# S5 output weights as three matmul operands, and a projection product on GpSimd

### What is the reference?

```python
lam_bar = jnp.exp(lam * dt)
b_bar = ((lam_bar - 1.0) / lam)[:, :, None] * b_c
bu = lax.complex(jnp.einsum('blgc,gpc->blgp', ug, jnp.real(b_bar)),
                 jnp.einsum('blgc,gpc->blgp', ug, jnp.imag(b_bar)))
_, states = lax.associative_scan(combine, (a, bu), axis=1)
y = (jnp.einsum('blgp,gcp->blgc', jnp.real(states), c_re.astype(f32))
     - jnp.einsum('blgp,gcp->blgc', jnp.imag(states), c_im.astype(f32)))
y = y.reshape(bsz, seq, D_MODEL) + d_skip.astype(f32) * u32
```

### What was edited?

The two imaginary-side products of the output weights are no longer subtracted from each other on GpSimd. They stay apart as parts 1 and 2 of a tile with three parts, and TensorE multiplies both with the imaginary operand; only part 0 is summed. The second product of the projection moves from VectorE to GpSimd, with both its buffers doubled. The signs of the imaginary parts are turned, so that sums and differences change places. Some tiles move in SBUF, and GpSimd waits for the second last octet's outputs but one (`y_mm`) before it splits the first dense weights.

```diff
-SETUP_X, SETUP_MS = 28, 32
+SETUP_X, SETUP_MS = 29, 32
+        forms = ((0, 0), (1, 1), (1, 2))
...
             def weights_mul(o, parts=range(3)):
-                wait(pool, w_done, 2 * o)
-                factors = ((c_sum, l_re), (PR("c_re"), l_dif), (PR("c_im"), l_sum))
+                wait(pool, y_mm, o - 2)
+                factors = ((PR("c_im"), l_sum), (PR("c_re"), l_dif), (c_sum, l_re))
...
-                for ri, (a, b) in enumerate(((0, 2), (1, 0))):
-                    tt(w_ri[o % 3][:, ri, :, 1:]..., w_mul[:, a, :, 1:]..., w_mul[:, b, :, 1:]..., sub)
+                to, third = (w_parts[o % 3][:, i, :, 1:].rearrange("p g j c -> p g (j c)") for i in (0, 2))
+                tt(to, to, third, add).then_inc(w_done, 1)
...
-            def project_im(o):
+            def project(o):
                 wait(pool, p_done, 2 * o - 2)
-                tt(k_im[:, o % 2], ... b_re ..., ... x_dif ..., mul).then_inc(k_part, 1)
+                for t, b, x in ((k_both, "b_im", x_sum), (k_im, "b_re", x_dif)):
+                    tt(t[:, o % 2], ... b ..., ... x ..., mul).then_inc(k_part, 1)
...
+            for w in w_parts:
+                nc.gpsimd.memset(w[:, 2, :, 0], 0.0).then_inc(zeroed, 1)
...
-            weights_mul(0, (0,))
+            weights_mul(0, (2,))
             wait(pool, setup_v, SETUP_X)
-            project_im(0)
-            project_im(1)
-            weights_mul(0, (1, 2))
+            project(0)
+            weights_mul(0, (0, 1))
+            project(1)
             weights_sum(0)
...
-            wait(pool, w_done, 2 * NO)
+            wait(pool, w_done, NO)
+            wait(pool, y_mm, NO - 2)
...
-            link(tt(x_dif[:], x_im[:], xre_ps, sub))
+            link(tt(x_dif[:], xre_ps, x_im[:], sub))
+            link(tt(x_sum[:], xre_ps, x_im[:], add))
             assert count[0] == SETUP_X
-            link(tt(xsum_ps, xre_ps, x_im[:], add))
...
-                tt(k_both[:], ... b_im ..., xsum_ps..., mul).then_inc(p_part, 1)
...
             def lags(o):
-                    for ri in range(2):
+                    for ri, part in forms:
                         for half, r in enumerate(halves):
                             mm(ps[r, 2, ...], p_0[:, ri, ...],
-                               w_ri[o % 3][:, ri, 2 * half + g2, 0:J, :]...
+                               w_parts[o % 3][:, part, 2 * half + g2, 0:J, :]...
...
             def outputs(o):
-                    for ri in range(2):
+                    for ri, part in forms:
                         for g in (g2, g2 + 1):
                             for e in range(2):
                                 last = mm(out_of(g, e), st[r, q, ri, g, 0:NK],
-                                          w_ri[o % 3][r, ri, g, 1:J + 1, :]...
+                                          w_parts[o % 3][r, part, g, 1:J + 1, :]...
```

More of the change, by code:

```diff
@@ L120 @@
 H_MLP = (KT, KT + OUT_TILES + KT + KT)
-SETUP_ARG, SETUP_EXP, SETUP_PH, SETUP_INV, SETUP_L, SETUP_X, SETUP_MS = 3, 2, 6, 9, 15, 28, 32
+SETUP_ARG, SETUP_EXP, SETUP_PH, SETUP_INV, SETUP_L, SETUP_X, SETUP_MS = 3, 2, 6, 9, 15, 29, 32
 SETUP_LAG0, SETUP_R8, SETUP_TURN, SETUP_RSTD = 3, 6, 10, 11
@@ L149, in build @@
         sb("h_first", [P, H_FIRST, L], where=before)
-        w_2 = sb("w_2", [P, 2, OGP, J + 1, C], where=before)
+        c_sum = sb("c_sum", [P, GP * C], where=before)
         before.close()
@@ L157, in build @@
         sb("slots_hi", [P, 2, D], where=early)
-        w_mul = sb("w_mul", [P, 3, OGP, J + 1, C], where=early)
+        w_2 = sb("w_2", [P, 3, OGP, J + 1, C], where=early)
         turn_k = sb("turn_k", [8, L], where=early)
         turn_t = sb("turn_t", [8, L], where=early)
-        sb("slots_lo", [P, 4 * D - 3 * OGP * (J + 1) * C - 2 * L], where=early)
+        sb("slots_lo", [P, 4 * D - 3 * OGP * (J + 1) * C - 3 * L], where=early)
         k_im = sb("k_im", [P, 2, OGP, J, C], where=early)
-        k_both = sb("k_both", [P, OGP, J, C], where=early)
+        k_both = sb("k_both", [P, 2, OGP, J, C], where=early)
         rs = sb("rs", [P, 2, OGP, NK], where=early)
@@ L202, in build @@
         prm = sb("prm", [P, N_PRM], where=s5)
-        c_sum = sb("c_sum", [P, GP * C], where=s5)
         cosk = sb("cosk", [P, GP, NK], where=s5)
@@ L210, in build @@
         x_dif = sb("x_dif", [P, GP, J], where=s5)
+        x_sum = sb("x_sum", [P, GP, J], where=s5)
         rstd_u = sb("rstd_u", [P, 2, NK], where=s5)
@@ L214, in build @@
         p_ri = sb("p_ri", [P, 2, 2, OGP, J, C], where=s5)
-        w_0 = sb("w_0", [P, 2, OGP, J + 1, C], where=s5)
-        w_1 = sb("w_1", [P, 2, OGP, J + 1, C], where=s5)
+        w_0 = sb("w_0", [P, 3, OGP, J + 1, C], where=s5)
+        w_1 = sb("w_1", [P, 3, OGP, J + 1, C], where=s5)
         v_ri = sb("v_ri", [P, 2, 2, OGP, P], where=s5)
@@ L223, in build @@
         s5.close()
-        w_ri, k_out = (w_0, w_1, w_2), (k_even, k_odd)
+        w_parts, k_out = (w_0, w_1, w_2), (k_even, k_odd)
+        forms = ((0, 0), (1, 1), (1, 2))
         b_sum = prm[:, PRM["g"][0]:PRM["g"][1]]
@@ L327, in build @@
         tanh_ps = ps[:, 4, 288:352].rearrange("p (n g) -> p n g", g=GP)
-        xsum_ps, xre_ps = (ps[:, 5, a:a + GP * J].rearrange("p (g n) -> p g n", n=J) for a in (0, 256))
+        xre_ps = ps[:, 5, 256:256 + GP * J].rearrange("p (g n) -> p g n", n=J)
         ident, ones = C_("ident"), C_("ones")
@@ L455, in weights_mul @@
             def weights_mul(o, parts=range(3)):
-                wait(pool, w_done, 2 * o)
-                factors = ((c_sum, l_re), (PR("c_re"), l_dif), (PR("c_im"), l_sum))
+                wait(pool, y_mm, o - 2)
+                factors = ((PR("c_im"), l_sum), (PR("c_re"), l_dif), (c_sum, l_re))
                 for i in parts:
                     c, l = factors[i]
-                    tt(w_mul[:, i, :, 1:], octet(c, o).unsqueeze(2).to_broadcast([P, OGP, J, C]),
+                    tt(w_parts[o % 3][:, i, :, 1:], octet(c, o).unsqueeze(2).to_broadcast([P, OGP, J, C]),
                        l[:, pairs_of(o), 1:].unsqueeze(3).to_broadcast([P, OGP, J, C]), mul).then_inc(w_part, 1)
@@ L465, in weights_sum @@
                 pool.wait_ge(w_part, 3 * o + 3)
-                wait(pool, y_mm, o - 2)
-                for ri, (a, b) in enumerate(((0, 2), (1, 0))):
-                    tt(w_ri[o % 3][:, ri, :, 1:].rearrange("p g j c -> p g (j c)"),
-                       w_mul[:, a, :, 1:].rearrange("p g j c -> p g (j c)"),
-                       w_mul[:, b, :, 1:].rearrange("p g j c -> p g (j c)"), sub).then_inc(w_done, 1)
-            def project_im(o):
+                to, third = (w_parts[o % 3][:, i, :, 1:].rearrange("p g j c -> p g (j c)") for i in (0, 2))
+                tt(to, to, third, add).then_inc(w_done, 1)
+            def project(o):
                 wait(pool, p_done, 2 * o - 2)
-                tt(k_im[:, o % 2], octet(PR("b_re"), o).unsqueeze(2).to_broadcast([P, OGP, J, C]),
-                   x_dif[:, pairs_of(o), :].unsqueeze(3).to_broadcast([P, OGP, J, C]), mul).then_inc(k_part, 1)
+                for t, b, x in ((k_both, "b_im", x_sum), (k_im, "b_re", x_dif)):
+                    tt(t[:, o % 2], octet(PR(b), o).unsqueeze(2).to_broadcast([P, OGP, J, C]),
+                       x[:, pairs_of(o), :].unsqueeze(3).to_broadcast([P, OGP, J, C]), mul).then_inc(k_part, 1)
             def inputs(o):
@@ L518, in _ @@
             nc.gpsimd.tensor_scalar(minus[:], ident, -1.0, 0.0, mul, add).then_inc(negated, 1)
-            project_im(2)
+            project(2)
             weights_mul(2)
@@ L523, in _ @@
             for o in range(3, NO):
-                project_im(o)
+                project(o)
                 weights_mul(o)
@@ L576, in lag0_weights @@
                 for ri, c in enumerate(("c_re", "c_im")):
-                    act_fn(w_ri[o % 3][:, ri, :, 0, :], octet(PR(c), o), ACT.Copy, scale=1.0 - 2.0 * ri).then_inc(w_lag0, 1)
+                    act_fn(w_parts[o % 3][:, ri, :, 0, :], octet(PR(c), o), ACT.Copy).then_inc(w_lag0, 1)
             a.wait_ge(setup_a, SETUP_R8)
@@ L925, in _ @@
             link(tt(l_re[:], cos_l[:], mag_ps, mul))
-            link(tt(l_sum[:], l_re[:], lim_ps, add))
-            link(tt(l_dif[:], l_re[:], lim_ps, sub))
+            link(stt(l_sum[:], l_re[:], -1.0, lim_ps, mul, sub))
+            link(tt(l_dif[:], lim_ps, l_re[:], sub))
             assert count[0] == SETUP_L
@@ L971, in project_mul @@
                    xre_ps[:, pairs_of(o), :].unsqueeze(3).to_broadcast([P, OGP, J, C]), mul).then_inc(p_part, 1)
-                tt(k_both[:], octet(PR("b_im"), o).unsqueeze(2).to_broadcast([P, OGP, J, C]),
-                   xsum_ps[:, pairs_of(o), :].unsqueeze(3).to_broadcast([P, OGP, J, C]), mul).then_inc(p_part, 1)
             def project_sum(o):
                 q = o % 2
-                v.wait_ge(p_part, 2 * o + 2)
-                v.wait_ge(k_part, o + 1)
+                v.wait_ge(p_part, o + 1)
+                v.wait_ge(k_part, 2 * o + 2)
```

(25 more changed lines are left out.)

### What did one profiled run look like?

How to read it: one execution, slowest core, us unless ns; L and a number is a source line. 1 busy time by engine, 2 the same in 40 slices (tenths; PEclk the granted TensorE clock), 3 DMA queues, 4 the chain that set the end, 5 groups by cost and what they waited for, 6 DMA issues and landing times.

```text
span 1022.2 us, 16652 instructions
## 1 busy us (share of the span) xinstructions
PE 996.6 (97%) x5850; PEld 821.8 (80%) x5850; DVE 822.5 (80%) x1155; ACT 484.9 (47%) x880; POOL 274.5 (27%) x232
## 2 busy tenths in 40 slices
PE   9789999999999999999999999999999999999996
PEld 4677888888888888888888776888888888888886
DVE  7994488698898988986895777889898898989845
ACT  7763323455354444543421878555455354444421
POOL 8995887400000000030967240010000000001150
PEclk9899999999999999999999999999999999999998
DMA  6124333222412223230333110232322412234012
GB/s 255 35 41 136 125 113 134 83 83 83 161 65 103 95 110 124 82 123 1 103 118 122 55 42 21 85 123 102 104 83 82 157 69 103 90 113 147 21 42 83
DMA packets 31877, 97.53 MB, mean 95 GB/s; under 512 B 10696, under 2 KB 13256, under 8 KB 27984
## 3 DMA queue, kind: packets, MB, share of 16 engines
q1 hardware_dynamic: 31824, 96.83, 27.4%
HBM read 92.36 MB, written 2.10 MB: 92 GB/s over the span
## 4 chain that ended last, share of the span: by engine, by line
PE 84%; DVE 6%; ACT 4%; issue 2%; SPq 1%; POOL 1%; DMA 1%; POOLq 0%; DVEq 0%; ACTq 0%
PE ps L1754 17%; PE ps L1757 9%; PE ps L1775 8%; PE ps L1776 8%; PE ps L1777 8%; PE ps L1714 6%; PE ps L1716 6%; PE ps L1715 6%; PE ps L1660 2%; PE ps L1662 2%; PE ps L1661 2%; DVE act L1076 2%; SPq L390 1%; PE ps L1947 1%; PE ps L1922 1%
## 5 line engine op out<-in xcount | busy, mean ns | idle before, releaser
L451 POOL TENSOR_TENSOR gate_sb<-gate_sb 128x1 f32<-128x1 f32 x52 | 18.4, 355 | 713.6 <-DMA raw<-panels_in 502.1
L1776 PE MATMUL ps<-hid,w_hi 128*128 128x512 f32 x384 | 150.5, 392 | 0.0
L1775 PE MATMUL ps<-hid,w_hi 128*128 128x512 f32 x384 | 150.4, 392 | 0.0
L1777 PE MATMUL ps<-hid,w_lo 128*128 128x512 f32 x384 | 149.6, 390 | 0.0
L703 ACT ACTIVATE s_hi<-w_raw 128x1024 fp32r<-128x1024 f32 (+1 forms) x104 | 87.8, 845 | 99.7 <-PE ps L1757 94.1
L540 POOL TENSOR_TENSOR w_lo<-raw,w_hi 128x1024 fp32r<-128x1024 f32 x52 | 130.2, 2505 | 4.3
L1754 PE MATMUL ps<-hid,s_hi 128*128 128x512 f32 x448 | 121.3, 392 | 0.7 <-ACT acc L767 0.7
L1714 PE MATMUL ps<-hid,w_hi 128*128 128x512 f32 x304 | 120.3, 396 | 0.0
L1715 PE MATMUL ps<-hid,w_hi 128*128 128x512 f32 x304 | 118.6, 390 | 0.0
L1716 PE MATMUL ps<-hid,w_lo 128*128 128x512 f32 x304 | 118.4, 390 | 0.0
L1186 DVE TENSOR_TENSOR s_lo<-w_raw,s_hi 128x1024 fp32r<-128x1024 f32 (+1 forms) x104 | 101.9, 990 | 17.7 <-ACT s_hi L703 10.1
(11 more groups left out here) (274 smaller groups left out, 2043.9 us busy)
## 6 DMA issues: line engine op xcount, KB each, us to landing
raw<-panels_in SPq DMA_DIRECT2D x108, 512.0 KB, 3.3
w_raw<-pairs_in SPq DMA_DIRECT2D x28, 1024.0 KB, 5.5
xy<-xu_in SPq DMA_DIRECT2D x4, 512.0 KB, 7.5
out<-h SPq DMA_DIRECT2D x8, 256.0 KB, 2.1
prm<-prm_in SPq DMA_DIRECT2D x1, 1280.0 KB, 5.7
h<-x_rows_in SPq DMA_DIRECT2D x1, 1280.0 KB, 12.8
h<-x_rows_in SPq DMA_DIRECT2D x1, 768.0 KB, 7.0
dd<-dd_in SPq DMA_DIRECT2D x1, 256.0 KB, 5.7
```

Of the source, the lines that this page charges most:

```text
L1775: mm(to, w_hi[:, s, w], hid[:, 0, 0, HK * par + k, :], start=(k == 0), stop=False)
L1776: mm(to, w_hi[:, s, w], hid[:, 0, 1, HK * par + k, :], start=False, stop=False)
L1777: last = mm(to, w_lo[:, s, w], hid[:, 0, 0, HK * par + k, :], start=False, stop=(k == HK - 1))
```

### How long did it take before?

| | |
|---|---|
| time, median of 3 runs (lowest to highest) | 1023.63 us (1023.41 to 1023.95) |
| the profiled execution's time, and its span | 1024.0 us, 1022.2 us |
| busy over the span: PE, PEld, DVE, ACT, POOL | 996.6, 821.8, 822.5, 484.9, 274.5 us |
| busy between 40 and 60 us: PE, DVE, ACT, POOL | 17.88, 19.35, 12.16, 19.77 of 20 us |
| busy between 60 and 80 us: PE, DVE, ACT, POOL | 17.69, 19.45, 13.65, 19.76 of 20 us |
| granted TensorE clock, mean of the span | 0.994 |

### What was predicted before the run?

The prediction took the state stage's chain through output matmuls, projection, lag matmuls, ScalarE's copies and Toeplitz stores as the bound. Added matmuls (3.5 us) and a later start (1.2 us) summed to 4.7 us: 1028.2 us, range 1025.5 to 1030.2.

### Did it help?

Run time stayed within half a per cent, up by 0.39%.

The changed kernel takes 1028.34 us (median of 20 runs, 1025.52 to 1030.87) against 1023.86 us before (median of 20 runs, 1023.07 to 1025.68): a ratio of 1.0039, with a 95% interval of 1.0032 to 1.0046. It is slower by about 0.4%, 4.5 us between the medians (4.0 us between the means, which give this ratio). Nine of the 20 runs took 1025.5 to 1027.4 us at a mean granted clock of 0.995 or 0.996, the other eleven 1028.2 to 1030.9 us at 0.992 to 0.995.

The account below looks back on a forecast made before the run.

Parts of the forecast that it names:

- more work for TensorE: State stage, per octet: 32 state matmuls become 48, about 0.52 us more; 16 lag matmuls become 24, about 0.46 us more.
- VectorE's lighter and GpSimd's equal load: State stage: VectorE loses one 0.68 us product per octet, GpSimd keeps seven operations; neither ends the chain, so counted as nothing.
- The step that failed: Lags of octet 2 to outputs of octets 6 and 7: added matmuls paid three and four times, 1.4 + 2.1 = 3.5 us.
- The start: Octets 0 and 1: GpSimd makes both projection products first, so scaled inputs, lag matmuls and ScalarE's copies come about 1.2 us later.

### Why was the prediction right, and where it was not?

The forecast was 1028.2 us and the time is 1028.34 us. The verdict and the cause, more work for TensorE, were right. The way from one to the other was right in part only: about 2 us were counted that did not come, and about 2 us came that were not counted. That the number was met so closely is luck; the runs themselves scatter from 1025.52 to 1030.87 us. (The 4.7 us of the forecast's sum on the 1023.63 us of the page before would be 1028.3 us, 0.1 more than was said.)

**The main cause holds.** With the third operand multiplied by nothing, and all else of the change in place, the kernel took 1.0005 of the time before (0.9996 to 1.0014). With the same number of matmuls added to the kernel before, and nothing else, it took 1.0028 (1.0016 to 1.0040). The whole change takes 1.0039 (1.0032 to 1.0046). So the 192 added matmuls are the main cause of the 4.5 us: without them nothing measurable is left, and alone they make 3.7 us by the medians (1.6 to 4.1 us by the interval). That VectorE's lighter and GpSimd's equal load would be worth nothing held too: with the matmuls left out and VectorE making the second product of the first two octets, the rest of the change measured 0.9995 (0.9985 to 1.0005).

**The step that failed** is the one that added each octet's extra matmuls to the chain that runs over the Toeplitz stores, three times for the lags and four times for the outputs, 3.5 us. The prices were roughly right: 0.44 us for the outputs (0.52 was said) and 0.26 us net for the lags (0.46 was said). But from the outputs of octet 2 to those of octet 6 the kernel takes 30.11 us after and 29.97 before, where the step has about 2 us more (29.94 with the matmuls alone). On that stretch TensorE waited 3.87 us for stores before and 1.47 us after: the 0.63 us that each of the four octets takes longer, 2.52 us, went into waits that shrank by 2.40 us. The likely reading, argued and not shown by itself, is that the chain of before was one route among several of nearly the same length; the waits fell on fewer octets. Only behind octet 6, where TensorE is full, was the price paid whole, 0.44 us each for the outputs of octets 6 and 7: from octet 6's outputs to the last octet's it takes 12.51 us after, 11.46 before and 12.28 with the matmuls alone.

**The term that was missing** lies 900 us further on. TensorE's program grew by 384 instructions, and its fetches, 16 KB packets that use the same DMA engines as the data, fell at other places. One fell into the transfer of the very last weight panel: the last nine of its 144 packets ended up to 2.0 us behind the others, and TensorE waited 1.85 us for that panel. That this wait comes with the length of the program is shown in both directions. Taking 64 of the added matmuls away removed it (GpSimd found the panel in place), and adding 64 to the kernel before produced one of 1.29 us; over the eight profiles, of both kernels and of six experiments, it stands in the four whose fetch meets the panel (1.29 to 1.89 us) and in none of the other four. It lengthens the kernel: from the last octet's outputs to the end the four profiles without it take 927.0 to 927.3 us, and the four with it 928.3, 928.7, 929.2 and 930.6 us, the last of them the changed kernel's, where the half clock follows the wait. The Trainium skill, in "Runtime: NRT & Kernel Launch", section "Instruction fetch mechanics", says that instructions are refilled in 16 KiB blocks of 256 and that crossing such a boundary is mostly hidden. The packet's size agrees (the fetch queue carried 32 packets before, 34 with 384 instructions more); that it is hidden holds here for TensorE's own stream, whose matmuls kept starting 0.12 us apart while the fetch ran (995.43 to 996.39 us), but not for the panel beside it.

**The start** was forecast as 1.2 us. The scaled inputs of the first octet do come 1.14 us later and ScalarE's copies 0.80 us later. Of the 0.80 us, 0.46 come with octet 0's added lag matmuls: with the third operand multiplied by nothing the inputs came just as late, the copies only 0.34 us later than before, and the kernel took 1.0005 of the time before (0.9996 to 1.0014), so the late inputs with all else but the matmuls cost 1.4 us at most by that interval. What the start is worth within the whole change stays open: the matmuls alone measured 1.0028 and the whole change 1.0039, a difference of about 1 us with intervals that overlap, and the run that was to put the start back, with VectorE making the second product of the first two octets again, did not move it: VectorE's product, now with both factors in SBUF, took 1.04 us beside GpSimd's and not 0.68, and the scaled inputs came at 21.70 us and the copies at 26.23.

**What stays open.** By the profiles the wait for the panel is 1.3 to 1.9 us of the 4.5 us. By the times alone it isn't shown: 64 matmuls added to the kernel before, with the wait in the profile, took 1.0007 (0.9998 to 1.0016), and how often the wait comes in executions without a profile is not known. The rest lies in the state stage and in the clock, and how it divides between the stage's first octets, the start, its last octets and the half clock was not settled. One profile of the stage doesn't decide it: the last octet's outputs were ready at 94.85 us before and at 98.49 after, but at 96.60 with the matmuls alone, and at 97.79 in a run without them in which the clock fell to half once more. With 64 of the added matmuls left out, and no wait for the panel, the other 128 and the late inputs took 1.0011 (0.9998 to 1.0024), about 1 us.

### What carries over to other kernels?

Work added to an engine that waits inside a loop of stores and loads first fills the waits: count what it costs from the period of the iterations in which that engine never waits, and from the places behind the loop where it is full, not once per turn of the chain. Matmuls added in one stage also lengthen the program, and the fetches of every later stage move; if the last transfer ahead of the end has little slack (here the panel landed 0.65 us before GpSimd took it up), look into its window of the DMA queues for an instruction packet. A hundred instructions more or less, 900 us earlier, switched a wait of 1.29 to 1.89 us on or off here.

### What did the runs show of the hardware that was not expected?

A 16 KB instruction fetch inside a 512 KB panel transfer left nine of the 144 packets for the end: the transfer took 3.97 us (994.11 to 998.08) and not 1.97 us (990.48 to 992.45). In all four such transfers the nine end one after another, mostly 0.15 or 0.16 us apart, the first of them 0.37 to 0.42 us after the fetch has ended (996.81 and 996.39 us here). Nine is the share of one of the 16 engines, so they seem to have stood behind the fetch on one engine; the traces here don't name the engine of a packet.

TensorE's granted clock fell to half for stretches of 3.4 or 6.8 us between 33 and 47 us, where it waits for ScalarE and for stores, but at other moments in each run. The row of 40 to 60 us has 0.83 here in the changed kernel (engines' busy time, granted clock, DMA share, GB/s):

```profile
40.00:60.00 20.00, 17.37 (x336) 15.93 (x338) 16.20 (x30) 10.43 (x25) 16.51 (x16) 0.83 0.16 31
```

and 1.00 in the run with the third operand left out, whose low stretch lay at 33.2 to 40.0 us:

```profile
40.00:60.00 20.00, 17.72 (x402) 15.81 (x406) 19.31 (x36) 13.76 (x35) 19.76 (x19) 1.00 0.18 34
```

In the first of them the sums and lags of octet 2 took 4.3 us (41.52 to 45.84), and 2.3 us (41.76 to 44.06) in the run that was to put the start back, which has the same matmuls and whose clock was full there. That difference of 2 us is still 1.6 us when the last octet's outputs are ready (98.49 and 96.93 us).

A VectorE product whose two factors lie in SBUF took 1.04 us beside a GpSimd product that took 1.51 us, where 0.68 and 1.05 us are the usual times; for the next octet the pair took 0.92 and 1.52 us. The Trainium skill, in "SBUF — State Buffer", section "Who interferes with whom", says that a VectorE instruction with two SBUF inputs contends with a GpSimd instruction that reads SBUF; these rows agree. The change moved the sum that this product reads from PSUM to SBUF; that this alone made the difference was not tried.
